# RWKV chunk loop: five fill blocks in every second slot instead of two or three in each

## The edit

SCAN's first 52 entries go from 2, 3, 2, 3, ... to 0, 5, 0, 5, ...; the sum over them stays 130, and the last six stay. 13 slots being odd, the empty ones are the even slots of rounds 0 and 2 and the odd slots of rounds 1 and 3. ScalarE's list of when it takes a finished chunk out of PSUM is drawn from the same SCAN.

```diff
-SCAN = [2 + k % 2 for k in range(SLOTS * NCH // 2)] + [4, 4, 4, 4, 3, 3]
+SCAN = [5 * (k % 2) for k in range(SLOTS * NCH // 2)] + [4, 4, 4, 4, 3, 3]
```

## The program it belongs to

```python
def step(S, inp):
    r_t, w_t, k_t, v_t, a_t, b_t = inp
    Sa = jnp.einsum('bhvk,bhk->bhv', S, a_t)
    S = S * w_t[:, :, None, :] + Sa[..., None] * b_t[:, :, None, :] + v_t[..., None] * k_t[:, :, None, :]
    return S, jnp.einsum('bhvk,bhk->bhv', S, r_t)
_, y = lax.scan(step, S0, xs)
...
proj = h @ w_in      # attention, RWKV, retention, gates: one projection
```

## The kernel as it stood

| | |
|---|---|
| time, median of 3 runs | 3458.96 us (3456.11 to 3468.29) |
| profiled execution: time / span | 3460.67 us / 3458.5 us |
| TensorE busy | 3207.3 us, 93% of the span |
| VectorE / ScalarE / GpSimd busy | 34% / 31% / 33% |
| chain that ended last | TensorE 84%, VectorE 8%, DMA 3% |
| mean granted TensorE clock | 0.949 |

### One profiled run, no edit

How to read it: one execution, slowest core, us unless ns; L and a number is a source line. 1 busy time by engine, 2 the same in 40 slices (tenths; PEclk the granted TensorE clock), 3 DMA queues, 4 the chain that set the end, 5 groups by cost and what they waited for, 6 DMA issues and landing times.

```text
span 3458.5 us, 51406 instructions
## 1 busy us (share of the span) xinstructions
PE 3207.3 (93%) x20632; PEld 2578.1 (75%) x20632; DVE 1173.9 (34%) x1516; ACT 1056.7 (31%) x1459; POOL 1125.0 (33%) x459
## 2 busy tenths in 40 slices
PE   6989997997999969999988899998999998889999
PEld 4878885874887857788766688786778876768877
DVE  5014442134111145622364711124552255651112
ACT  2432323222222233311444222222421243422221
POOL 2431111441444523211312344443321131334444
PEclk8998788998999989999999899999999999989999
DMA  4222322221222313211513222332321251422223
GB/s 184 97 74 86 100 88 70 93 85 38 92 97 93 105 57 115 95 63 57 187 64 137 79 86 96 97 103 85 110 93 60 66 190 56 152 67 97 97 96 117
DMA packets 100376, 330.53 MB, mean 96 GB/s; under 512 B 9744, under 2 KB 10000, under 8 KB 99088
## 3 DMA queue, kind: packets, MB, share of 16 engines
q1 hardware_dynamic: 73648, 273.85, 24.0%
q10 hardware_dynamic: 26592, 54.66, 4.4%
HBM read 299.64 MB, written 28.84 MB: 95 GB/s over the span
## 4 chain that ended last, share of the span: by engine, by line
PE 84%; DVE 8%; DMA 3%; ACT 2%; DVEq 2%; issue 1%; SPq 0%; ACTq 0%
PE psum L323 67%; PE psum L565 7%; PE psum L434 2%; DVEq L1248 2%; DMA H<-scratch 1%; PE psum L390 1%; DMA w_raw<-in_fills 1%; DMA arena<-in_w_ada 1%; PE psum L400 1%; DVE arena L1471 1%; DVE arena L1339 1%; PE psum L445 1%; PE psum L385 1%; DVE XL L1251 0%; DVE arena L1272 0%
## 5 line engine op out<-in xcount | busy, mean ns | idle before, releaser
L295 POOL TENSOR_TENSOR w_lo<-w_raw,w_hi 128x1024 fp32r<-128x1024 f32 x455 | 1124.8, 2473 | 2325.1 <-ACT w_hi L817 2059.7
L323 PE MATMUL psum<-XH,w_hi 128*128 128x512 f32 x2720 | 1113.8, 409 | 59.9 <-DVE XL L1251 59.9
L323 PE MATMUL psum<-XH,w_lo 128*128 128x512 f32 x2720 | 1073.7, 395 | 0.0
L323 PE MATMUL psum<-XL,w_hi 128*128 128x512 f32 x2720 | 1071.7, 394 | 0.0
L323 PEld LDWEIGHTS psum<-XH,w_hi 128*128 128x128 f32 x2720 | 520.2, 191 | 198.2 <-issue 85.5
L817 ACT ACTIVATE w_hi<-w_raw 128x1024 fp32r<-128x1024 f32 x436 | 459.5, 1054 | 569.9 <-PE psum L323 535.4
L323 PEld LDWEIGHTS psum<-XH,w_lo 128*128 128x128 f32 x2720 | 520.2, 191 | 110.9 <-issue 9.6
L323 PEld LDWEIGHTS psum<-XL,w_hi 128*128 128x128 f32 x2720 | 518.7, 191 | 112.3
L323 PE MATMUL psum<-HH,w_hi 128*128 128x512 f32 x848 | 340.6, 402 | 30.2 <-DVE HL L1251 24.3
L323 PE MATMUL psum<-HH,w_lo 128*128 128x512 f32 x848 | 338.3, 399 | 0.0
L323 PE MATMUL psum<-HL,w_hi 128*128 128x512 f32 x848 | 337.0, 397 | 0.0
(11 more groups left out here) (278 smaller groups left out, 2356.3 us busy)
## 6 DMA issues: line engine op xcount, KB each, us to landing
w_raw<-in_fills SPq DMA_DIRECT2D x488, 512.0 KB, 3.4
scratch<-arena ACTq DMA_DIRECT2D x86, 256.0 KB, 2.0
arena<-scratch ACTq DMA_DIRECT2D x10, 1024.0 KB, 7.1
arena<-in_w_ada SPq DMA_DIRECT2D x4, 2048.0 KB, 19.9
H<-scratch ACTq DMA_DIRECT2D x4, 2048.0 KB, 14.6
scratch<-H SPq DMA_DIRECT2D x2, 2048.0 KB, 9.1
arena<-scratch ACTq DMA_DIRECT2D x2, 2048.0 KB, 9.7
arena<-scratch ACTq DMA_DIRECT2D x2, 1792.0 KB, 20.2
```

What stands on the lines that cost most here:

```text
L295: nc.gpsimd.tensor_tensor(w_lo[:, j * FILL:(j + 1) * FILL], w_raw[:, (j % 2) * FILL:(j % 2 + 1) * FILL], w_hi[:, j * FILL:(j + 1) * FILL]. ...
L323: ins = mm(out_ap, wt[:, w:w + 128], xt[:, x0:x0 + T], start=first and k == 0 and o == 0, stop=last and k == n - 1 and o == 2)
```

## On the chip

Run time went up by 1.6%.

The changed kernel takes 3520.99 us (median of 4 runs, 3519.53 to 3524.13) beside 3458.69 us before: a ratio of 1.0162, 95% interval 1.0147 to 1.0177, slower by 62 us.

The account below looks back on a forecast made before the run. TensorE was taken as the bound; per layer, 28 us of exposed hand-overs less 7 us of saved changes made 21 us, 42 for two, less 4 already there: 38 us slower, 3497 us, range 3479 to 3514.

Parts of the forecast that it names:

- a hand-over of one VectorE operation: Behind an empty even slot VectorE masks the product: 0.9 us exposed each, 7 per layer.
- one of two: Behind an empty odd slot two VectorE operations must end first: 1.5 us exposed each, 8 per layer.
- the longer ones: Slot 0 to 1 in round 0, 1 to 2 in rounds 1 and 3, 12 to 0 after rounds 0 and 2: about 2 us each.
- round 2 hidden: In round 2 a state step between the empty even slot and the waiting odd slot hides nearly all hand-overs.
- each change to fills that goes: Switching from small matmuls to fills and back costs 0.27 us; 26 fewer per layer save 7 us.
- 38 us net: Whole kernel: 42 us for two layers, less some 4 us of such waits there already, leaving 38 us slower.
- "about 2 us" for slot 1 to 2 of rounds 1 and 3: Hand-over from slot 1 to 2 in rounds 1 and 3: three or four operations in a row, about 2 us.
- a granted clock of 1.00: In the chunk loop TensorE was taken as busy 64.63 of 65 us at a granted clock of 1.00.

## Review

### Why the prediction was right in direction and too small

**Main cause, shown.** The loop runs four rounds of 13 slots. A slot's small matmuls need what VectorE made of the slot before, and the fill blocks between two slots give TensorE something else to do meanwhile. With no fill block between, TensorE waits, unless the matmuls of a state step stand there. With 13 slots to a round, "every second slot" changes sides from round to round. In rounds 1 and 3 the slots left empty are those whose successor has no step ahead of it, and these rounds took 50.2 of the 56.3 us that the two loops gained (68.5 and 67.4 us in place of 55.4). With the new pattern in rounds 1 and 3 alone the kernel took 33 us longer than before, in rounds 0 and 2 alone 9 us. With the empty slots of rounds 1, 2 and 3 each followed by a state step, the blocks still in fives, and round 0 as before, the time was that of before (ratio 0.9997, interval 0.9986 to 1.0009).

**What the 56.3 us are made of**, by the rounds' lengths (62.85 us is a round 1 or 3 with the new pattern in rounds 1 and 3 alone, 64.23 us one of the changed kernel with the chunk's end moved by two blocks, both at full clock):

| | us |
|---|---|
| hand-overs in rounds 1 and 3, less saved changes to fills: 4 x 7.4 (62.85 against 55.43 us, that pattern alone) | 29.7 |
| slot 12 of rounds 0 and 2 empty: its two blocks are done in rounds 1 and 3 instead, 4 x 1.37, and a wait of 1.81 us stands in their place | 5.5 |
| round 0 up to slot 12: 47.06 against 44.06 us, 47.01 against 43.47 | 6.5 |
| round 2 up to slot 12 | -0.5 |
| VectorE's addition held up by GpSimd: 4 x (2.48 - 0.69) | 7.2 |
| half clock after that wait, the rest of 68.53, 68.54, 67.40, 67.47 over 64.23 us | 7.9 |

**Right: which hand-overs show, and their size.** The prediction set 0.9 us for a hand-over of one VectorE operation and 1.5 for one of two, some 2 us for the longer ones, round 2 hidden, 0.27 us saved for each change to fills that goes, 38 us net. The waits measured were 0.93 and 1.59 us, 1.8 us behind slot 12 and 2.13 behind slot 1 without GpSimd in the way; round 2 changed by -0.2 us; the first four lines of the table, which hold these terms, make 41.2 us.

**Wrong: "about 2 us" for slot 1 to 2 of rounds 1 and 3.** The prediction priced this wait at about 2 us, which is what it is with VectorE's operations at the durations they have alone. The change also moved the end of a chunk (the weights of eight fill blocks; when one ends, ScalarE and GpSimd split the next) into slot 0 of both rounds, so GpSimd's split ran beside the one operation of the chain with two SBUF inputs, and the wait was 3.92 us. This was there to be counted (80 blocks ahead of the loop, chunks of eight), and the trace of before shows the same addition at 2.48 us beside GpSimd in round 0. The Trainium skill, SBUF — State Buffer, section "SBUF: two separate sides", states that a VectorE operation with two SBUF inputs and a GpSimd operation that reads SBUF lock each other out for the whole instruction. The trace agrees: 2.48 us in place of 0.69, while an operation with a PSUM input kept its duration beside GpSimd (line 1576 started at 1652.33 and took 0.68, while GpSimd ran from 1651.76 to 1654.11). With the chunk's end moved so that no split ran there, the addition took 0.69 us again.

**Wrong: a granted clock of 1.00 taken over from before.** The prediction has no term for a slower clock. Behind the 3.92 us wait it fell to half in four rounds of four, which cost 1.4 to 2.5 us each. With the chunk's end moved two blocks on, the wait was 2.13 us and the clock fell in one round of four; 13.4 us of the two loops came back: the table's last two lines, 15.0 us, less 1.5 us in the one round where the clock still fell. (Those lines are worked out from this run's rounds, so their sum is no second proof; the durations and the clock are.) Why the same wait of 2.13 us let the clock fall in one round and not in three others stays open. The Trainium skill, TensorE: Matmul & The Clock Gate, section "What's actually happening", says that the default state is the throttled one and activity lifts it; these rows agree: 0.65 to 0.77 in the slot behind the wait, 1.00 over the 48.2 us that follow in each of the four rounds.

These two terms, 15.0 us, are what carried the time past the range: the 41.2 us of the terms that held, with the 6 us below, would have made some 3506 us, inside 3479 to 3514.

**Not settled.** The time rose by 62 us and the loops by 56. In the two profiles the first small matmul of layer 1's loop already starts at 1434.37 in place of 1429.51 us, with no changed work ahead of it, and in the run with all fives behind odd slots of rounds 1 to 3, also unchanged up to there, it started at 1433.47 us. The start of the loop scatters by 4 to 5 us, and the six are of that size. The kernel before scatters as much: its 18 executions beside the experiments have a median of 3464.89 us, in place of 3458.69, and that is 56 us below the changed kernel's. So the six may be no cost of the change at all; no run separated them.

### What to carry to other kernels

Filler between dependent small steps is worth what its place hides: ask of each gap what else TensorE has to do before it needs the answer, and leave empty only the gaps that have such work. A pattern of period two over a loop of odd length changes sides each time round. And a move of filler also moves when its buffers are refilled: count where each chunk ends, and see whose operations the refill then meets.

### What the runs showed of the hardware

A 128x512 addition on VectorE with both inputs in SBUF took 2.48 us in place of 0.69 when GpSimd's 128x1024 subtraction (2.34 us) had begun 0.40 us ahead of it; it ended 0.54 us after GpSimd did. In all 43 such meetings of the six traces the addition ended 0.55 to 0.60 us after GpSimd's operation. Where the addition began first (five times) it took 0.69 us, and in four of these GpSimd's operation took 2.57 to 2.89 us. The 48 VectorE operations with one PSUM input that met a GpSimd operation in lines 1573 and 1576 took 0.68 to 0.69 us.

TensorE's clock fell to half behind a wait of 3.92 us, four times in four, in rounds in which TensorE was busy 57 to 58 of 67 to 69 us; behind one of 2.1 us twice in eight; behind none of the waits of 0.7 to 1.8 us in rounds that lack a longer one. The price lies after the wait: 48 small weight loads took up to 3.49 us in place of 1.88.
